# Gated scan: attention block by predicated copies instead of masked product and strided sum, state query on Pool

## The chip, the cores and the metric

The kernel runs on one core of one Trainium2 chip. The metric is the device time of one execution in microseconds (us). A core has TensorE (PE; its weight loads are shown as PEld), VectorE (DVE), ScalarE (ACT), Pool (POOL, also GpSimd) and SyncE (SP), each with its own queue of instructions; they meet only through semaphores.

## The reference, cut to what matters

The reference is a two-layer transformer: a gated linear attention layer (GLA), a latent attention layer, and a convolutional feed-forward layer behind each. The change lies in the scan of the GLA layer alone. It runs forward and backward over 256 context and 1024 latent tokens, in 4 heads of 128 key and 256 value columns, with the state of the context carried into the latent tokens:

```python
def step(s, inp):
    qc, kc, vc, gc = (t.astype(F32) for t in inp)
    g = jnp.cumsum(gc, axis=2)
    diff = g[:, :, :, None, :] - g[:, :, None, :, :]
    decay = jnp.exp(jnp.where(mask, diff, -jnp.inf))
    att = jnp.einsum('bhik,bhjk,bhijk->bhij', qc, kc, decay)
    o = jnp.einsum('bhij,bhjv->bhiv', att, vc) + jnp.einsum('bhik,bhkv->bhiv', qc * jnp.exp(g), s)
    g_last = g[:, :, -1:, :]
    s = s * jnp.exp(g_last[:, :, 0, :, None]) + jnp.einsum('bhjk,bhjv->bhkv', kc * jnp.exp(g_last - g), vc)
    return s, o
```

Here `gc` is the logarithm of the gate of each token and key column. The pair (i, j) of a chunk has its own decay for each of the 128 key columns, so `att` is no single matrix product.

## The kernel before

The scan (`gla_scan`, L624 to L961) works in chunks of 128 tokens, ten of them (`NT`), and in each in 8 units: u = 0 to 3 are the heads of the forward direction, u = 4 to 7 those of the backward direction, each direction at its own chunk. All is in float32.

**The attention block.** The 128 tokens of a chunk are halved seven times (`LEVELS`). Every pair of tokens (i, j), j before i, is parted by exactly one level, at the middle of one block of that level, and its decay is the product of the decay from j to the middle and from the middle to i. So a unit needs for each level one decayed query and one decayed key and one 128x128 product of them; the eighth product is that of the undecayed pair, for the diagonal. A mask of zeros and ones says for each of the eight products which cells belong to it; no cell belongs to two.

**One unit, engine by engine.** A unit's `e` (tile `decay`) has ten blocks (`NBLK`) of 128 columns: seven levels, the diagonal's (`DIAG`), the decay since the start of the chunk (`CUM`) and the decay to its end (`REST`).

- TensorE: `decay` (L731) makes the ten blocks' exponents with matmuls of the log gates and a constant matrix `tree`; `products` makes the eight level products into 1024 columns of PSUM (L741, the diagonal L745) and turns the key block for the state (L751); `output` (L759, L763, L766) makes the state's and the attention block's part of the output and the addition to the state. Its order in the body of a unit is: products(u), decay(u + 2), in units 2 and 6 the gate matmul of the next chunk (L721), output(u - 1).
- ScalarE: copies the turned key block (L843), then takes the exponential of the ten blocks of unit u + 2 into one of two buffers of `e` (L827); in some units it also works at the next chunk's gates.
- Pool: multiplies the key with all ten blocks of `e` (L701), as soon as `e` is there.
- VectorE: in each unit, in this order: `query(u + 1)` (L891, the query times seven blocks), `attention(u)` (L909: all eight products times the mask, out of PSUM into SBUF; L913: a reduce over the eight with stride 128 gives the attention block `att`), `update(u - 1)` (L921 adds to the output, L926 to the state), `query_state(u + 1)` (L900: the query times block `CUM`, for the state's part of the output; L903: the last column of `CUM` into `fade`, the factor of the state), and in six of the eight units one of three instructions on the gates of the next chunk (L871, L878, L883).

**What sets the order.** The instructions of each engine are written out in the order above, and a queue runs strictly in it. `products(u)` waits for both the decayed query and key of u and for L909 of u - 1, which frees the eight PSUM blocks. `decay(u + 2)` waits until ScalarE has read the exponents of unit u + 1. The exponential of unit u + 2 waits for the readers of the same buffer: key product, state query and fade of unit u. `steps` (L671) gives the chunks: three written out, a loop over six with registers for the chunk numbers, and the last written out.

The two parts of VectorE that the change touches:

```python
dve.tensor_tensor(masked[:, :], c.psf[:, TREE_PS:TREE_PS + LB], mask[:, d, :], ALU.mult)   # L909
dve.tensor_reduce(att[:, u % 2, :], masked[:, :].rearrange("p (b t) -> p t b", t=P), AX.X, ALU.add)  # L913
```

## Time and profile before

| | |
|---|---|
| time, median of 3 runs | 3864.23 us (3859.42 to 3868.66) |
| span of the profiled execution | 3862.2 us |
| busy over the span | PE 89%, DVE 59%, ACT 28%, POOL 30% |
| the scan, first to last masked product | 616.6 to 1054.9 us |
| mean granted TensorE clock | 0.955 of full speed |

The span is the time from the first to the last instruction of one profiled execution, and the only time that the profile gives of it; the runs' times are of executions without the profiler. The median of the runs lies 2.0 us above the span. The page of the profile gives the busy time of each engine over the whole span, while the change lies in about 12% of it, so that the views of that stretch tell more than the page does. Durations of one instruction are from its start to its end as the profiler saw them. On VectorE the next one can start up to 0.1 us before the end of the one in front, so that the distance from start to start is what an instruction costs in a row of them.

### The profile page before, as it was taken

The numbers are of one execution on the slowest core, as the hardware profiler recorded it, in microseconds if no ns is written. First come the engines' busy times: TensorE is split into PE (matmuls) and PEld (weight loads), VectorE is DVE, ScalarE is ACT, GpSimd is POOL, SyncE is SP. The second block draws the span as 40 slices with busy tenths as digits, with TensorE's granted clock in tenths as the row PEclk, the third lists the DMA queues.
The fourth block names the chain that finished last, engine by engine and source line by source line (L and its number), as shares of the span: only waits on it lengthen the run. The fifth ranks groups of instructions, "written<-read, shape, count | busy, mean of one in ns | idle before, by whom it ended". The sixth has DMA issues, their size and how long they took to land. (4 is left out here: it accounts for less than half of the span.)

```text
span 3862.2 us, 50367 instructions
## 1 busy us (share of the span) xinstructions
PE 3451.8 (89%) x18252; PEld 2829.4 (73%) x18252; DVE 2291.9 (59%) x2710; ACT 1065.4 (28%) x1412; POOL 1151.3 (30%) x588
## 2 busy tenths in 40 slices
PE   7898996888878999999999667888888879999998
PEld 2387995777666888888888446777776668888886
DVE  7810008999964566666666615655564356666666
ACT  5621113333333111111111323444443131111111
POOL 6822214555422222222222022212120333333331
PEclk9999998999989999999999888999999989999999
DMA  9602211000041111011010100000000211111111
GB/s 353 242 30 74 79 52 73 1 0 0 0 149 39 39 44 38 33 43 37 33 38 22 66 13 5 5 9 4 4 4 10 78 60 45 49 49 49 49 49 54
DMA packets 51599, 194.94 MB, mean 50 GB/s; under 512 B 6400, under 2 KB 18560, under 8 KB 47040
## 3 DMA queue, kind: packets, MB, share of 16 engines
q1 hardware_dynamic: 36112, 163.46, 12.1%
q10 hardware_dynamic: 15408, 30.42, 2.2%
q8 instruction: 51, 0.84, 0.1%
q14 instruction: 28, 0.23, 0.0%
HBM read 174.98 MB, written 18.87 MB: 50 GB/s over the span
## 5 line engine op out<-in xcount | busy, mean ns | idle before, releaser
L1269 DVE SCALAR_TENSOR_TENSOR resid<-ps,mod,resid 128x512 f32<-128x512 f32 (+1 forms) x880 | 601.9, 697 | 472.2 <-PE ps L1165 471.7
L1172 PE MATMUL ps<-hf_hi,up_hi 128*128 128x512 f32 (+1 forms) x1760 | 653.4, 371 | 31.0 <-DVE hf_lo L335 22.0
L1172 PE MATMUL ps<-hf_lo,up_hi 128*128 128x512 f32 (+1 forms) x1760 | 652.6, 371 | 0.0
L1172 PE MATMUL ps<-hf_hi,up_lo 128*128 128x512 f32 (+1 forms) x1760 | 650.7, 370 | 0.0
L1140 POOL TENSOR_SCALAR up_hi<-up_raw 128x1024 fp32r<-128x1024 f32 x88 | 94.4, 1073 | 1161.9 <-PE ps L1172 1100.7
L1172 PEld LDWEIGHTS ps<-hf_hi,up_hi 128*128 128x128 f32 x1760 | 335.0, 190 | 88.3 <-issue 34.3
L1172 PEld LDWEIGHTS ps<-hf_hi,up_lo 128*128 128x128 f32 x1760 | 334.4, 190 | 56.5
L1172 PEld LDWEIGHTS ps<-hf_lo,up_hi 128*128 128x128 f32 x1760 | 335.2, 190 | 51.4
L1165 PE MATMUL ps<-act_hi,dn_hi 128*128 128x512 f32 (+1 forms) x880 | 332.8, 378 | 18.4 <-DVE act_lo L1290 16.1
L1221 ACT ACTIVATE conv<-ps,conv_w 128x1280 f32<-128x1280 f32 (+1 forms) x88 | 115.5, 1313 | 803.7 <-PE ps L1172 803.4
L1165 PE MATMUL ps<-act_lo,dn_hi 128*128 128x512 f32 (+1 forms) x880 | 326.3, 371 | 0.0
L1165 PE MATMUL ps<-act_hi,dn_lo 128*128 128x512 f32 (+1 forms) x880 | 325.3, 370 | 0.0
L701 POOL TENSOR_TENSOR k_decayed<-decay,qk 128x1280 f32<-128x1280 f32 x80 | 233.5, 2919 | 228.6 <-ACT decay L827 207.0
L1864 DVE TENSOR_TENSOR pt_lo<-ps,pt_hi 128x512 fp32r<-128x512 f32 (+1 forms) x192 | 114.9, 598 | 204.9 <-ACT pt_hi L1767 204.4
L863 DVE MEMSET o<- 128x10240 f32 x1 | 8.6, 8592 | 367.0 <-issue 367.0
L1165 PEld LDWEIGHTS ps<-act_hi,dn_hi 128*128 128x128 f32 x880 | 166.1, 189 | 71.1 <-DVE resid L1269 20.9
L1143 POOL TENSOR_TENSOR up_lo<-up_raw,up_hi 128x1024 fp32r<-128x1024 f32 x88 | 213.3, 2424 | 7.3
L741 PE MATMUL ps<-q_decayed,k_decayed 128*128 128x128 f32 x1120 | 144.0, 281 | 59.3 <-DVE masked L909 57.9
L595 PE MATMUL ps<-wvr_hi,h_hi 128*128 128x256 f32 x640 | 182.2, 285 | 15.2 <-POOL wvr_lo L581 15.2
L741 PEld LDWEIGHTS ps<-q_decayed,k_decayed 128*128 128x128 f32 x1120 | 134.0, 193 | 83.1 <-issue 82.1
L1165 PEld LDWEIGHTS ps<-act_lo,dn_hi 128*128 128x128 f32 x880 | 166.6, 189 | 28.6
L1165 PEld LDWEIGHTS ps<-act_hi,dn_lo 128*128 128x128 f32 x880 | 166.2, 189 | 28.8
(232 smaller groups left out, 7582.5 us busy)
## 6 DMA issues: line engine op xcount, KB each, us to landing
adaw<-in_adaw SPq DMA_DIRECT2D x24, 2048.0 KB, 7.9
up_raw<-in_up SPq DMA_DIRECT2D x88, 512.0 KB, 3.3
dn_raw<-in_dn SPq DMA_DIRECT2D x44, 512.0 KB, 3.2
vr<-vr_out ACTq DMA_DIRECT2D x80, 128.0 KB, 1.9
wvr_raw<-in_wvr SPq DMA_DIRECT2D x8, 1024.0 KB, 5.1
x<-in_xT ACTq DMA_DIRECT2D x1, 5120.0 KB, 20.9
v<-vr SPq DMA_DIRECT2D x1, 5120.0 KB, 19.5
r<-vr ACTq DMA_DIRECT2D x10, 512.0 KB, 3.8
```

Source lines behind the costliest of these rows:

```text
L595: mm = pe.matmul(c.ps[:, u % RING, 0:W], a[:, k, t * P:(t + 1) * P], b[:, s, k, :], start=(k == 0 and a is h_hi and b is w_hi), stop=(k == ...
L701: pool.tensor_tensor(kd[u % 2][:, :].rearrange("p (b t) -> p b t", t=P), e[:, u % 2, :].rearrange("p (b t) -> p b t", t=P), qk[:, GH + h, ...
L741: pe.matmul(c.psf[:, TREE_PS + b * P:TREE_PS + (b + 1) * P], kd[u % 2][:, b * P:(b + 1) * P], qd[:, u % 2, b * P:(b + 1) * P], start=True, ...
L863: dve.memset(o[:, :, :], 0.0).then_inc(o_added, 1)
L1140: pool.tensor_scalar(up_hi[:, half, :, :], up_raw[:, half, :, :], 1.0, 1.0, ALU.mult, ALU.mult).then_inc(up_hi_set, 1)
L1143: pool.tensor_tensor(up_lo[:, half, :, :], up_raw[:, half, :, :], up_hi[:, half, :, :].bitcast(F32), ALU.subtract).then_inc(up_split, 1)
L1165: mm = pe.matmul(c.ps[:, 6 + j % 2, 0:w], a[:, s, m * P:(m + 1) * P], b[:, s, t:t + w], start=(a is dn_hi and b is act_hi), stop=(a is dn_lo))
L1172: mm = pe.matmul(c.psf[:, at:at + w], a[:, half, k, :], b[:, k, t:t + w], start=(k == 0 and a is up_hi and b is h_hi), stop=(k == KD - 1 a ...
L1221: act.activation(y[:, half, span], u(half), ACT.Identity, scale=cw[:, bass.ds(f * 8 + (half * 4 + 1), 1)], bias=cw[:, bass.ds(f * 8 + (hal ...
L1269: dve.scalar_tensor_tensor(resid[:, m, t:t + w], c.ps[:, 6 + j % 2, 0:w], c.mod[:, gate + m, cond[t]:cond[t] + 1], resid[:, m, t:t + w], A ...
L1864: dve.tensor_tensor(pt_lo[:, k0:k0 + w, at], c.psf[:, T_PS:T_PS + w * P].rearrange("p (k t) -> p k t", t=P), pt_hi[:, k0:k0 + w, at].bitca ...
```

## The change

The masked product and the reduce go. In their place VectorE issues four predicated copies per unit (`PICKS`, half of the eight product blocks), each over two neighbouring blocks of PSUM, 256 columns: where the mask's word isn't zero, the value is copied to `chosen`, a tile of two blocks for each direction, and elsewhere the old value stays. Each copy waits for the one before it. Since each cell belongs to one product, after the four copies each cell holds its value in one half or the other and zero in its other half; the zero is written once, at the start of the scan, and stays, since the masks are the same in all units of a direction. `attention_sum` adds the two halves to `att`.

`query_state` leaves VectorE. Its product is issued by Pool behind the unit's key product, after the wait for the output two units back; the copy of the last column is issued by ScalarE (`fading`) ahead of the exponential. The blocks of `e` change places, so that Pool's key product takes nine instead of ten. ScalarE's exponential now also waits for `q_set` of its buffer. VectorE's loop over six chunks is written out, so that all its ten chunks are.

```diff
@@ -40,8 +40,8 @@
 RANK = 16
 TAU = 16.0
 LEVELS = 7
-DIAG, CUM, REST = LEVELS, LEVELS + 1, LEVELS + 2
-NBLK = LEVELS + 3
+DIAG, REST, CUM = LEVELS, LEVELS + 1, LEVELS + 2
+NPAIR, NKEY, NBLK = LEVELS + 1, LEVELS + 2, LEVELS + 3
 
 MH, NOPE, ROPE = 8, 128, 64
 QK_W = NOPE + ROPE
@@ -634,9 +634,10 @@
 
 
     nc, U = c.nc, 2 * GH
-    LB = CUM * P
+    LB = NPAIR * P
     tree = c.at("tree", 141, [P, 2, NBLK * P], F32R)
-    mask = c.at("mask", 151, [P, 2, LB])
+    mask = c.at("mask", 151, [P, 2, (NPAIR) * P])
+    chosen = c.at("chosen", 205, [P, 2, 2, P])
     state = c.at("state", 159, [P, U, GDV])
     e = c.at("decay", 167, [P, 2, NBLK * P])
     w2 = c.at("w2", 177, [64, GH * GDK])
...
@@ -668,13 +670,18 @@
     def ends(s):
         return isinstance(s, int) and s == NT - 1
 
-    def steps(eng, body):
+    def steps(eng, body, unrolled=False):
 
 
         L = NT - 1
         body(eng, 0, (0, 1), (1, 0), None)
         body(eng, 1, (1, 0), (2, L), (0, 1))
         body(eng, 2, (2, L), (3, L - 1), (1, 0))
+        if unrolled:
+            for i in range(3, L):
+                body(eng, i, (i, L + 2 - i), (i + 1, L + 1 - i), (i - 1, L + 3 - i))
+            body(eng, L, (L, 2), None, (L - 1, 3))
+            return
         with eng.Fori(3, L, 1) as i:
             body(eng, i, (i, i * -1 + (L + 2)), (i + 1, i * -1 + (L + 1)), (i + (-1), i * -1 + (L + 3)))
         body(eng, L, (L, 2), None, (L - 1, 3))
@@ -700,9 +707,12 @@
                     pool.wait_ge(turned, s * U + (u + 1))
                     pool.tensor_tensor(
                         kd[u % 2][:, :].rearrange("p (b t) -> p b t", t=P),
-                        e[:, u % 2, :].rearrange("p (b t) -> p b t", t=P),
-                        qk[:, GH + h, bass.ds(chunk[d] * P, P)].unsqueeze(1).broadcast_to([P, NBLK, P]),
+                        e[:, u % 2, 0:NKEY * P].rearrange("p (b t) -> p b t", t=P),
+                        qk[:, GH + h, bass.ds(chunk[d] * P, P)].unsqueeze(1).broadcast_to([P, NKEY, P]),
                         ALU.mult).then_inc(k_set, 1)
+                    pool.wait_ge(o_done, s * U + (u + 1))
+                    pool.tensor_tensor(qs[:, u % 2, :], e[:, u % 2, CUM * P:NBLK * P],
+                                       qk[:, h, bass.ds(chunk[d] * P, P)], ALU.mult).then_inc(qs_set, 1)
             steps(pool, body)
 
         @block.tensor
@@ -736,7 +746,7 @@
                 d, h = divmod(u, GH)
                 pe.wait_ge(q_set, s * U + (u + 1))
                 pe.wait_ge(k_set, s * U + (u + 1))
-                pe.wait_ge(masked_set, s * U + u)
+                pe.wait_ge(picked, (s * U + u) * PICKS)
                 for b in range(LEVELS):
                     pe.matmul(c.psf[:, TREE_PS + b * P:TREE_PS + (b + 1) * P],
                               kd[u % 2][:, b * P:(b + 1) * P], qd[:, u % 2, b * P:(b + 1) * P],
@@ -748,7 +758,7 @@
                 pe.wait_ge(kt_set, s * U + u)
 
                 pe.wait_ge(gate_read, NT * 2 if ends(s) else s * 2 + (2 + (u > 2) + (u > 6)))
-                pe.transpose(c.psf[:, GATE_PS:GATE_PS + P], kd[u % 2][:, REST * P:NBLK * P],
+                pe.transpose(c.psf[:, GATE_PS:GATE_PS + P], kd[u % 2][:, REST * P:NKEY * P],
                              c.ident[:, :]).then_inc(turned, 1)
 
             def output(s, u, chunk):
@@ -793,6 +803,14 @@
         def _(act):
             act.preload_act_table_set("natural_log_exp_and_others")
 
+            def fading(s, u):
+
+                last = CUM * P + (P - 1 if u // GH == 0 else 0)
+                act.wait_ge(e_set, s * U + (u + 1))
+                act.wait_ge(s_set, s * U + (u + U - 3))
+                act.activation(fade[:, u % 4:u % 4 + 1], e[:, u % 2, last:last + 1], ACT.Copy
+                               ).then_inc(fade_set, 1)
+
             def gate_input(s, d, chunk):
                 q = 32 * d
                 if d or not begins(s):
@@ -822,8 +840,9 @@
                 act.wait_ge(e_done, s * U + (u + 1))
                 if not begins(s) or u >= 2:
                     act.wait_ge(qs_set, s * U + (u - 1))
+                    act.wait_ge(q_set, s * U + (u - 1))
+                    act.wait_ge(k_set, s * U + (u - 1))
                     act.wait_ge(fade_set, s * U + (u - 1))
-                    act.wait_ge(k_set, s * U + (u - 1))
                 act.activation(e[:, u % 2, :], c.psf[:, E_PS:E_PS + NBLK * P], ACT.Exp,
                                scale=1.0 / TAU).then_inc(e_set, 1)
 
@@ -842,6 +861,7 @@
                     act.wait_ge(ks_done, s * U + (u + 1))
                     act.activation(kt[:, u % 2, :], c.psf[:, GATE_PS:GATE_PS + P], ACT.Copy
                                    ).then_inc(kt_set, 1)
+                    fading(s, u)
                     if u + 2 < U:
                         decay(s, u + 2)
                     elif nxt:
@@ -861,6 +881,7 @@
         @block.vector
         def _(dve):
             dve.memset(o[:, :, :], 0.0).then_inc(o_added, 1)
+            dve.memset(chosen[:, :, :, :], 0.0).then_inc(cleared, 1)
             for u in range(U):
                 dve.memset(state[:, u, :], 0.0).then_inc(s_set, 1)
             dve.wait_ge(tree_set, 1)
@@ -893,25 +914,27 @@
                     e[:, u % 2, 0:LEVELS * P].rearrange("p (b t) -> p b t", t=P),
                     qc.unsqueeze(1).broadcast_to([P, LEVELS, P]), ALU.mult).then_inc(q_set, 1)
 
-            def query_state(s, u, chunk):
-                d, h = divmod(u, GH)
-                last = CUM * P + (P - 1 if d == 0 else 0)
-                dve.wait_ge(o_done, s * U + (u + 1))
-                dve.tensor_tensor(qs[:, u % 2, :], e[:, u % 2, CUM * P:REST * P],
-                                  qk[:, h, bass.ds(chunk[d] * P, P)], ALU.mult).then_inc(qs_set, 1)
-                dve.wait_ge(s_set, s * U + (u + U - 3))
-                dve.tensor_copy(fade[:, u % 4:u % 4 + 1], e[:, u % 2, last:last + 1]).then_inc(fade_set, 1)
-
             def attention(s, u):
+
                 d = u // GH
                 dve.wait_ge(tree_done, s * U + (u + 3))
                 dve.wait_ge(att_set, s * U + u)
-                dve.tensor_tensor(masked[:, :], c.psf[:, TREE_PS:TREE_PS + LB], mask[:, d, :],
-                                  ALU.mult).then_inc(masked_set, 1)
-                dve.wait_ge(masked_set, s * U + (u + 1))
+                for n in range(PICKS):
+                    if n:
+                        dve.wait_ge(picked, (s * U + u) * PICKS + n)
+                    at = (2 * n) * P
+                    dve.copy_predicated(
+                        chosen[:, d, :, :].rearrange("p b t -> p (b t)"),
+                        mask[:, d, 2 * n * P:2 * (n + 1) * P].bitcast(mybir.dt.int32),
+                        c.psf[:, TREE_PS + at:TREE_PS + at + 2 * P]).then_inc(picked, 1)
+
+            def attention_sum(s, u):
+
+                d = u // GH
+                dve.wait_ge(picked, (s * U + u) * PICKS + PICKS)
                 dve.wait_ge(o_done, s * U + (u + 1))
-                dve.tensor_reduce(att[:, u % 2, :], masked[:, :].rearrange("p (b t) -> p t b", t=P),
-                                  AX.X, ALU.add).then_inc(att_set, 1)
+                dve.tensor_tensor(att[:, u % 2, :], chosen[:, d, 0, :], chosen[:, d, 1, :], ALU.add
+                                  ).then_inc(att_set, 1)
 
             def update(s, u, chunk):
                 d, h = divmod(u, GH)
@@ -931,8 +954,8 @@
                 gate_negative(0, d)
                 gate_sum(0, d)
                 gate_low(0, d)
+            dve.wait_ge(cleared, 1)
             query(0, 0, (0, 1))
-            query_state(0, 0, (0, 1))
 
             def body(dve, s, chunk, nxt, prev):
                 for u in range(U):
@@ -941,14 +964,11 @@
                     elif nxt:
                         query(s + 1, 0, nxt)
                     attention(s, u)
+                    attention_sum(s, u)
                     if u:
                         update(s, u - 1, chunk)
                     elif prev:
                         update(s + (-1), U - 1, prev)
-                    if u + 1 < U:
-                        query_state(s, u + 1, chunk)
-                    elif nxt:
-                        query_state(s + 1, 0, nxt)
                     if nxt and u in (2, 6):
                         gate_negative(s + 1, u // 4)
                     if nxt and u in (3, 7):
@@ -957,7 +977,7 @@
                         gate_low(s + 1, 0)
                     if prev and u == 0:
                         gate_low(s, 1)
-            steps(dve, body)
+            steps(dve, body, unrolled=True)
             update(NT - 1, U - 1, (NT - 1, 2))
 
 
@@ -1958,7 +1978,7 @@
 
     t = np.arange(P)
     tree = np.zeros((2, P, NBLK, P), np.float32)
-    mask = np.zeros((2, P, CUM, P), np.float32)
+    mask = np.zeros((2, P, NPAIR, P), np.float32)
     for level in range(LEVELS):
         size = P >> level
         middle = t // size * size + size // 2 - 1
```

## Rows read from the trace of the kernel before

**Rows 1.** The page's part 1, busy time of the engines over the span.
```profile
PE 3451.8 (89%) x18252; PEld 2829.4 (73%) x18252; DVE 2291.9 (59%) x2710; ACT 1065.4 (28%) x1412; POOL 1151.3 (30%) x588
```

**Rows 2.** Windows: length, busy us (x instructions) of PE, PEld, DVE, ACT, POOL; clock; the scan.
```profile
610.00:1062.00 452.00, 387.56 (x2349) 322.95 (x2347) 446.91 (x613) 164.46 (x250) 232.42 (x80) 0.99 0.00 0
```

**Rows 3.** One source line: durations min/median/max in ns, first and last start.
```profile
L909 DVE TENSOR_TENSOR masked<-ps,mask x80: 1204/1216/1232, 616.6 to 1054.9; 128x1024 f32<-128x1024 f32 x80
```

**Rows 4.** Waits, 610 to 1065 us: us in total, times, longest.
```profile
PE ps L741 <- DVE masked L909: 57.9, 60, 2.4
```

**Rows 5.** Timeline: start us, us, engine, line, operation, idle before; one unit.
```profile
851.31 1.12 PE L721 MATMUL ps<-w,g_chunk 17*128 17x512 f32 x2
853.76 1.72 PE L741 MATMUL ps<-q_decayed,k_decayed 128*128 128x128 f32 x14
857.25 0.59 PE L763 MATMUL ps<-v,att 128*128 x2
857.54 1.22 DVE L909 TENSOR_TENSOR masked<-ps,mask 128x1024 f32<-128x1024 f32 x1
857.68 0.59 PE L766 MATMUL ps<-v,k_turned 128*128 x2
858.90 1.80 PE L741 MATMUL ps<-q_decayed,k_decayed 128*128 128x128 f32 x14 [0.62 <-DVE masked L909]
860.68 0.42 DVE L921 TENSOR_TENSOR o<-ps,o 128x256 f32 x1
861.40 0.29 DVE L900 TENSOR_TENSOR q_for_state<-decay,qk 128x128 f32<-128x128 f32 x1
861.67 0.69 DVE L878 SCALAR_TENSOR_TENSOR lg<-gate,gate_log 128x512 f32<-128x512 f32 x1
862.25 1.24 ACT L827 ACTIVATE decay<-ps 128x1280 f32<-128x1280 f32 x1 [0.90 <-PE ps L731]
862.27 1.09 DVE L891 TENSOR_TENSOR q_decayed<-decay,qk 128x896 f32<-128x896 f32 x1
863.27 1.22 DVE L909 TENSOR_TENSOR masked<-ps,mask 128x1024 f32<-128x1024 f32 x1
863.66 2.90 POOL L701 TENSOR_TENSOR k_decayed<-decay,qk 128x1280 f32<-128x1280 f32 x1 [2.31 <-ACT decay L827]
864.52 1.97 DVE L913 TENSOR_REDUCE att<-masked 128x128 f32<-128x1024 f32 x1
1045.73 1.21 DVE L909 TENSOR_TENSOR masked<-ps,mask 128x1024 f32<-128x1024 f32 x1
1050.84 1.22 DVE L909 TENSOR_TENSOR masked<-ps,mask 128x1024 f32<-128x1024 f32 x1
```

**Rows 6.** Timeline, the first units of the scan.
```profile
608.94 6.72 POOL L701 TENSOR_TENSOR k_decayed<-decay,qk 128x1280 f32<-128x1280 f32 x2 [21.48 <-issue]
609.84 2.99 DVE L900 TENSOR_TENSOR q_for_state<-decay,qk 128x128 f32<-128x128 f32 x1
612.82 3.79 DVE L891 TENSOR_TENSOR q_decayed<-decay,qk 128x896 f32<-128x896 f32 x1
```

**Rows 7.** Timeline of the modulation stage, Pool and VectorE.
```profile
32.10 0.61 POOL L182 TENSOR_TENSOR x_sq<-x 128x256 f32<-128x256 f32 x1 [30.19 <-DMA x<-in_xT]
41.16 5.91 DVE L239 TENSOR_TENSOR adaw_lo<-adaw,adaw_hi 128x2048 fp32r<-128x2048 f32 x2
42.38 2.54 POOL L182 TENSOR_TENSOR x_sq<-x 128x256 f32<-128x256 f32 x1
```

**Rows 8.** Lines by form: busy us, mean ns; nearest to the new instructions.
```profile
L921 DVE TENSOR_TENSOR o<-ps,o 128x256 f32<-128x256 f32 x32 | 13.3, 416 | 1.2 <-PE ps L763 1.2
L1558 POOL TENSOR_TENSOR wuk_lo<-wukv,wuk_hi 128x128 fp32r<-128x128 f32 x8 | 3.7, 461 | 0.7
L1741 ACT ACTIVATE stats<-stats 128x4 f32<-128x4 f32 x16 | 3.3, 206 | 0.5
```

More of the change, by code:

```diff
@@ L649, in gla_scan @@
     lg_lo = c.at("lg_lo", 191, [P, 2, GH * GDK], F32R)
-    qd = c.at("q_decayed", 195, [P, 2, LB])
+    qd = c.at("q_decayed", 195, [P, 2, LEVELS * P])
     qs = c.at("q_for_state", 203, [P, 2, P])
-    masked = c.at("masked", 204, [P, LB])
-    kd = [c.at("k_decayed0", 208, [P, NBLK * P]), c.at("k_decayed1", 218, [P, NBLK * P])]
+    kd = [c.at("k_decayed0", 208, [P, NKEY * P]), c.at("k_decayed1", 218, [P, NKEY * P])]
     g1s = c.at("g1_chunk", 19.25, [64, P])
@@ L657, in gla_scan @@
     (small, v_in, tree_set, g1_copied, gate_done, gate_read, neg_set, exp_set, log_set, lg_set, lgh_set,
-     lg_split, e_done, e_set, q_set, qs_set, fade_set, k_set, tree_done, turned, kt_set, masked_set, att_set,
+     lg_split, e_done, e_set, q_set, qs_set, fade_set, k_set, tree_done, turned, kt_set, cleared, picked, att_set,
      o_done, o_added, ks_done, s_set) = c.sems(
@@ L661, in gla_scan @@
         "log_set", "lg_set", "lgh_set", "lg_split", "e_done", "e_set", "q_set", "qs_set", "fade_set", "k_set",
-        "tree_done", "turned", "kt_set", "masked_set", "att_set", "o_done", "o_added", "ks_done", "s_set")
+        "tree_done", "turned", "kt_set", "cleared", "picked",
+        "att_set", "o_done", "o_added", "ks_done", "s_set")
+    PICKS = (NPAIR) // 2
     E_PS, TREE_PS, O_PS, KS_PS, GATE_PS = 0, 3 * BANK, 5 * BANK, 6 * BANK, 7 * BANK
```

## The prediction

> **What bounds the kernel now.** I read the page first: VectorE is busy 59% of the span and TensorE 89% [rows 1], which says nothing of the one stage that the change touches. So next the stretch of the gated scan in the windows view: there VectorE is busy 446.9 of 452.0 us and TensorE 387.6 [rows 2]. The masked product starts 80 times from 616.6 to 1054.9 us [rows 3]: 438.3/79 = 5.55 us for one unit (one head and direction of one chunk). The waits of the scan agree: TensorE idles 57.9 us for the masked product [rows 4].
>
> The timeline then gives one unit. VectorE goes from masked product to masked product in 863.27 - 857.54 = 5.73 us where a gate instruction stands in the unit, and in 1050.84 - 1045.73 = 5.11 where none does [rows 5]; a chunk of eight units has six gate instructions, so 6 x 5.73 + 2 x 5.11 = 44.6 us, 5.57 a unit, which agrees with the 5.55 over all. Its steps from start to start [rows 5]: masked product 1.25, reduce 1.90, output and state 0.72 (860.68 to 861.40), query for the state and fade 0.27 (861.40 to 861.67), gate 0.60, query 1.00; sum 5.74.
>
> **A second thing to see is how VectorE and Pool meet.** At 608.94 Pool's key product starts; the 128-column query product on VectorE starts at 609.84 and lasts 2.99 us [rows 6], against 0.29 at 861.40 [rows 5]. At 612.82 the 896-column query takes 3.79 us for 1.09 and ends at 616.61, 0.95 after Pool's second product (608.94 + 6.72 = 615.66): its columns stream only once Pool is done. It goes the other way too: Pool's squares of 256 columns take 0.61 us alone and 2.54 beside VectorE's products of two SBUF tiles [rows 7]. So a VectorE product with both inputs in SBUF and a Pool product exclude each other, whole instructions long, and each hands over to the one already waiting (at 609.84 Pool, which waited since 608.94, went first). The masked product, whose one input is in PSUM, and the reduce, which has one input, are not held: at 863.27 and 864.52 they lie across Pool's product of 863.66 to 866.56 and last 1.22 and 1.97 [rows 5]; the masked product's longest of 80 is 1.232 [rows 3]. The kernel before fits around this: Pool's 2.9 us fall just under these 3.15 us of masked product and reduce.
>
> **The change, part by part.** *Picks.* Out go masked product and reduce, 3.15 us. In come four predicated copies of 256 columns from PSUM, each waiting for the last. The trace has no predicated copy. The nearest row is the 256-column add from PSUM, 0.41 us [rows 8]; the wait costs 0.03 (masked product 1.22 long, next start 1.25 on), so 0.445 a pick, 3 x 0.445 + 0.41 = 1.75 us. Bounds: below, a quarter of the masked product, 0.31, as if only columns counted; above, the reduce's 1.92 ns a column and a fixed 0.15, 0.64 + 0.03 = 0.67. I take 0.445, since the operands lie in the same memories.
> The Trainium skill (VectorE: DVE Perf Modes, "The TRN2 errata") gives 120 + columns cycles at 0.96 GHz for a source in PSUM, an estimate of 0.39 us a pick; its rule to minimise the count of operations speaks against four in place of two. The sum by it would be some 9 us lower than mine.
> *The sum of the two halves* is a product of two SBUF tiles of 128 columns: 0.28 us like the state query, but exclusive with Pool.
> *The state query* leaves VectorE, with the fade 0.27, and goes to Pool. Bounds: 0.29 (a tenth of the key product) and 0.61 (256 columns, rows 7); I take the 128-column product, 0.46 [rows 8]. Pool's key product falls from ten blocks to nine, 2.91 x 0.9 = 2.62. The new instruction waits for the output two units back, and the next key product is queued behind it. ScalarE's exponential, which waits for it too, comes a unit and more later.
> *The fade* is on ScalarE a copy of about 0.2 us [rows 8] ahead of the exponential, which has 0.90 us of idle there [rows 5]: nothing. The unrolled loop of VectorE issues the same instructions: nothing, for the two rows of 5.11 are from the last chunk, which is unrolled already, and with them the mean over all units comes out. The memset of 512 columns falls in the start of the stage.
>
> **The new cycle.** Take the start of a unit's products on TensorE, S. From it, by rows 5: exponential starts 862.25 - 858.90 = 3.35, Pool may start 4.76 (863.66). The output of the unit before is done at S + 4.15 (857.25 + 0.59 - 853.76, and 0.07 that a start which waited takes more, by eye), so Pool's state query runs S + 4.32 to 4.78 and the key product of the unit two on from S + 4.85 to K = S + 7.47.
> VectorE on time would end its picks near S + 3.8 (products about 2.0, picks 1.75), sum, output, and the state update (TensorE's last product ends at S + 4.58) at S + 4.99, and only then start its query or its gate instruction. Pool has taken the turn at 4.85. The query waits until K, the next picks follow behind it, and TensorE's next but one products wait for these picks. From then VectorE is late: its picks end after S + 4.85, so that already the sum falls into Pool's product and waits until K. Behind it stand, in order, output, state, gate, query and the next picks, on which TensorE waits: 0.07 + 0.72 + 1.00 + 1.75 = 3.54, and 0.60 with a gate. The loop over two units is 0.13 (VectorE to TensorE, 858.76 to 858.90) + 7.47 + 3.54 = 11.14 us, or 11.74: 5.57 or 5.87 a unit. The cover that the reduce gave is gone; what is removed from VectorE comes back as waiting for Pool.
> Unit by unit over a chunk, the picks end at the time of two units before + 11.14, or + 11.74 where the unit between has a gate (units 0, 2, 3, 4, 6, 7). With -5.7 and 0 for the last two of the chunk before: unit 0 ends at 6.0, unit 1 at 11.7, unit 2 at 17.2. In units 2 and 6 TensorE's gate matmuls put output and Pool about 1.1 us later (851.31, 1.12 us) [rows 5]: the sum escapes, the gate instruction at 18.1 does not, since the key product has begun at 18.0 and ends at 20.6; it ends 0.5 later, then 1.00 and 1.75: unit 3 at 23.9. There the state query waits for VectorE's query until 22.2, the key product ends at 25.35, + 4.14: unit 4 at 29.5. Unit 5 at 35.6 (TensorE starts unit 4 at 24.0), unit 6 at 40.6, units 7 and 0 as 3 and 4: 47.6 and 53.2. A chunk is 53.2 - 6.0 = 47.2 or 47.6 - 0 = 47.6: 47.4 us against 44.6. Nine such chunks: +25.2. The last has no gates: 8 x (5.57 - 5.11) = +3.7. Together +29 on 3862.2 us of profile; the median of the runs shown is 2.0 above the profile, so 3893 us.
> The Trainium skill (SBUF — State Buffer, "Who interferes with whom") states this as a rule: one port pair is shared, a VectorE instruction with two SBUF inputs or a Pool instruction holds it to its end and the other fully blocks, and `tensor_reduce` never contends. That the reduce is spared, rows 5 bear out. It speaks against this change, as it trades a spared instruction for one that is not, and adds a holder. By a count of columns alone the change would come out as rival one.
>
> **Rivals.** *One: VectorE gets its turn first, or the exclusion doesn't bind.* Then VectorE needs 5.74 - 3.15 - 0.27 + 1.78 + 0.21 (the sum's step) = 4.31 us and TensorE is the bound: unstalled it goes from 853.76 to 857.68 + 0.43 = 4.35, plus 1.12 in two of eight units, 37.0 us a chunk. 9 x 7.6 + 8 x 0.76 = 74 less: 3791. For it: Pool's turn is won by 0.14 us only (4.85 to 4.99). Against: six of eight units have a gate instruction, which lets Pool in behind it, and VectorE once late doesn't return.
> *Two: only the sum slips in ahead of Pool*, the query still waits. The loop is 0.13 + 7.47 + 0.93 + 1.75 = 10.28, and 0.57 with a gate: 5.14 or 5.43, a chunk 42.9, 9 x 1.7 = 15 less: 3849. Against: it needs picks done by S + 4.8 in each unit while units are 5.1 apart.
> *Three: the picks read their old destination as a second SBUF input* and are held by Pool as well. The last two of four then come behind K, too, 0.89 us on the loop, 0.45 a unit, +36 on the forecast: 3929. The masked product with a mask in SBUF is not held; nothing shows the destination's part.
>
> **Chances.** Forecast 64%, its own range 3864 (picks 0.31: -22; state query 0.29: -7) to 3935 (picks 0.67: +36; state query 0.61: +6). Rival one 16%, two 12%, three 4%, others between 4%. The range 3840 to 3945 takes in rivals two and three and leaves out one. What can be told from no change is 0.2%, 7.7 us: faster 0.28 (one, two), same 0.07, slower 0.65 (forecast without its low end, and three).
>
> **What would show it.** Right: VectorE's sum, gate and query lines with means far above 0.28, 0.69 and 1.09; Pool's key product near 2.62 and starting about 4.85 us after the products; starts of a unit's products 5.6 to 5.9 apart; TensorE idle ahead of its products for picks, more than 57.9 us. Wrong: sum at 0.28 and query at 1.09 in most units with TensorE idle under 20 us (rival one); picks other than 0.41 change the size, not the sign.

## The result, and the profile after

| | before | after |
|---|---|---|
| time, median | 3862.5 us (4 runs, 3859.4 to 3868.7) | 3890.2 us (4 runs, 3885.2 to 3895.3) |
| ratio to before | | 1.0072 [1.0057, 1.0086] |
| span of the profiled execution | 3862.2 us | 3893.5 us |
| memset of `o` to the last state update | 578.2 to 1060.9: 482.7 us | 571.9 to 1084.1: 512.2 us |

The change costs 27.7 us. The profiled execution is the slowest of its four, so that its scan, 29.5 us longer, is a little more than the median shows. It is one of the runs of the table: its time is 3895.3 us at a span of 3893.5, and the other runs after have the same distance of 1.7 to 1.8 us between the two, so that this is an offset of every run and not the difference of executions with and without the profiler. The other stages of the program differ by -6 and +8 us between the two profiles; nothing in them was changed. Chunks are counted from 0 to 9 here. The trace also shows that VectorE and Pool don't meet through semaphores alone, which is what the rest is about.

The page's part 1 for the kernel after (before: [rows 1]) shows VectorE as busy as before in all, and Pool with 80 instructions more:

```profile
PE 3461.1 (89%) x18252; PEld 2838.5 (73%) x18252; DVE 2295.5 (59%) x2791; ACT 1073.6 (28%) x1492; POOL 1170.1 (30%) x668
```

Windows over the scan, columns as in [rows 2]: VectorE is again busy for nearly the whole stretch, TensorE for 388 of 470 us where it was 388 of 452. The second row is one stretch in which TensorE's granted clock fell to 0.93.

```profile
610.00:1080.00 470.00, 387.68 (x2322) 323.29 (x2321) 447.45 (x686) 170.30 (x328) 242.39 (x157) 0.98 0.00 1
750.00:850.00 100.00, 83.49 (x473) 70.30 (x472) 94.39 (x143) 35.53 (x69) 49.85 (x32) 0.93 0.00 0
```

Three source lines, columns as in [rows 3]. The 320 picks lie within 0.03 us of each other. The sum of the two halves is 0.29 us where nothing holds it, and 1.23 in the median. So VectorE is busy in the page and still at a standstill: a held instruction counts as busy.

```profile
L936 DVE TENSOR_TENSOR att<-chosen x80: 291/1227/2215, 611.8 to 1080.7; 128x128 f32<-128x128 f32 x80
L926 DVE COPY_PREDICATED chosen<-mask,ps x320: 427/443/452, 609.9 to 1080.2; 128x256 f32<-128x256 int32 x160
L892 DVE SCALAR_TENSOR_TENSOR gate_log<-gate x20: 685/2914/3165, 593.8 to 1032.2; 128x512 f32<-128x512 f32 x20
```

Waits of the scan, 606 to 1095 us (before: [rows 4], 57.9 us): TensorE now waits 81.3 us for the picks.

```profile
PE ps L751 <- DVE chosen L926: 81.3, 56, 2.1
POOL q_for_state L714 <- PE ps L773: 219.4, 77, 6.1
```

Lines by form over 606 to 1092 us, columns as in [rows 8]:

```profile
L708 POOL TENSOR_TENSOR k_decayed<-decay,qk 128x1152 f32<-128x1152 f32 x80 | 213.4, 2667 | 25.3 <-issue 22.4 <-ACT decay L846 2.9
L926 DVE COPY_PREDICATED chosen<-mask,ps 128x256 f32<-128x256 int32 x320 | 141.2, 441 | 12.1 <-PE ps L755 3.9
L912 DVE TENSOR_TENSOR q_decayed<-decay,qk 128x896 f32<-128x896 f32 x79 | 89.1, 1128 | 3.8 <-ACT decay L846 3.8
L714 POOL TENSOR_TENSOR q_for_state<-decay,qk 128x128 f32<-128x128 f32 x80 | 39.6, 496 | 219.4 <-PE ps L773 219.4
L904 DVE TENSOR_TENSOR lg_lo<-lg,lg_hi 128x512 fp32r<-128x512 f32 x18 | 18.7, 1038 | 0.0
L811 ACT ACTIVATE fade<-decay 128x1 f32<-128x1 f32 x80 | 15.6, 195 | 0.2
L899 DVE SCALAR_TENSOR_TENSOR lg<-gate,gate_log 128x512 f32<-128x512 f32 x18 | 12.2, 679 | 0.0
```

The timeline of two units, columns as in [rows 5]; they follow the stretch at the lower clock. At 852.70 Pool takes its turn; the gate instruction starts at 853.07 and, 0.68 us long where it is alone, ends at 855.90, 0.55 after Pool's end (855.35). The query and the picks stand behind it, and TensorE idles 1.86 us until 858.75. In the next unit Pool is in from 857.19 to 859.81, and the sum, started at 858.73, ends at 859.97 instead of after 0.29.

```profile
851.66 0.29 DVE L936 TENSOR_TENSOR att<-chosen 128x128 f32<-128x128 f32 x1
852.29 0.46 POOL L714 TENSOR_TENSOR q_for_state<-decay,qk 128x128 f32<-128x128 f32 x1 [4.94 <-PE ps L773]
852.38 1.73 PE L751 MATMUL ps<-q_decayed,k_decayed 128*128 128x128 f32 x14
852.70 2.65 POOL L708 TENSOR_TENSOR k_decayed<-decay,qk 128x1152 f32<-128x1152 f32 x1
853.07 2.83 DVE L904 TENSOR_TENSOR lg_lo<-lg,lg_hi 128x512 fp32r<-128x512 f32 x1
855.83 1.08 DVE L912 TENSOR_TENSOR q_decayed<-decay,qk 128x896 f32<-128x896 f32 x1
856.83 1.86 DVE L926 COPY_PREDICATED chosen<-mask,ps 128x256 f32<-128x256 int32 x4
857.19 2.62 POOL L708 TENSOR_TENSOR k_decayed<-decay,qk 128x1152 f32<-128x1152 f32 x1
858.73 1.24 DVE L936 TENSOR_TENSOR att<-chosen 128x128 f32<-128x128 f32 x1
858.75 1.83 PE L751 MATMUL ps<-q_decayed,k_decayed 128*128 128x128 f32 x14 [1.86 <-DVE chosen L926]
```

These two units are not the usual ones. The instruction of L904 is held in 3 of 18 cases (starts 802.3, 828.3 and 853.1 us) and takes 0.68 us in the others. In an undisturbed chunk Pool has its turn before the sum of unit 0 or 4, so that the sum is held and the gate instruction behind it is free:

```profile
899.60 2.63 POOL L708 TENSOR_TENSOR k_decayed<-decay,qk 128x1152 f32<-128x1152 f32 x1
900.18 2.19 DVE L936 TENSOR_TENSOR att<-chosen 128x128 f32<-128x128 f32 x1
903.02 0.68 DVE L904 TENSOR_TENSOR lg_lo<-lg,lg_hi 128x512 fp32r<-128x512 f32 x1
```

From sum to sum, units 1 to 7 of an undisturbed chunk (chunk 6, at full clock) and unit 0 of the next take 6.34, 4.77, 7.29, 5.38, 6.35, 4.78, 7.50 and 5.38 us: 47.8, against 44.6 before.

### The profile page after: what moved, and what is told of

Its sections match the earlier page's. It is cut to its first block and busy times, and to the rows that moved or that the text cites. A ratio compares the mean times of both kernels' runs of the same rounds, so it can differ in the third digit from the quotient of the medians.

```text
span 3893.5 us, 50531 instructions
## 1 busy us (share of the span) xinstructions
PE 3461.1 (89%) x18252; PEld 2838.5 (73%) x18252; DVE 2295.5 (59%) x2791; ACT 1073.6 (28%) x1492; POOL 1170.1 (30%) x668
## 3 DMA queue, kind: packets, MB, share of 16 engines
q8 instruction: 69, 1.13, 0.1%
## 5 line engine op out<-in xcount | busy, mean ns | idle before, releaser
L751 PE MATMUL ps<-q_decayed,k_decayed 128*128 128x128 f32 x1120 | 148.1, 285 | 82.9 <-DVE chosen L926 81.3
L708 POOL TENSOR_TENSOR k_decayed<-decay,qk 128x1152 f32<-128x1152 f32 x80 | 213.4, 2667 | 25.3 <-issue 22.4
```

The costliest lines, as they stand in the source:

```text
L708: pool.tensor_tensor(kd[u % 2][:, :].rearrange("p (b t) -> p b t", t=P), e[:, u % 2, 0:NKEY * P].rearrange("p (b t) -> p b t", t=P), qk[:, ...
L751: pe.matmul(c.psf[:, TREE_PS + b * P:TREE_PS + (b + 1) * P], kd[u % 2][:, b * P:(b + 1) * P], qd[:, u % 2, b * P:(b + 1) * P], start=True, ...
```

## The experiments

My theory is that of the forecast: VectorE and Pool exclude each other, and since the change VectorE comes second. Against it stand that the picks or the state query on Pool are themselves dearer than what they replace, and that nothing but the number of columns on VectorE counts. Edits are of the kernel after, if not said otherwise; times are medians, ratios are to the kernel before.

**picks_alone.** The state query and the fade stay on VectorE as before; Pool has only the key product of nine blocks.

```diff
-                    pool.wait_ge(o_done, s * U + (u + 1))
-                    pool.tensor_tensor(qs[:, u % 2, :], e[:, u % 2, CUM * P:NBLK * P], ...
...
-                    fading(s, u)
...
+                    if u + 1 < U:
+                        query_state(s, u + 1, chunk)     # VectorE, behind update
...
```

> The picks and the sum of the halves as in the changed kernel, state query and fade back on VectorE, Pool with the nine-block key product alone. Theory A (VectorE's two-SBUF instructions and Pool's key product exclude each other, and the picks took away the cover): the loop of two units is 0.13 + 7.38 + 0.07 + 0.72 + 0.27 + 1.00 + 1.87 = 11.44, 12.04 with a gate; a chunk about 48.2, as slow as the changed kernel: 3885 to 3898 us. Rival B (the slowdown comes from the state query on Pool, which makes the key product wait for the output; the picks by themselves save VectorE time): VectorE's own steps are 5.74 - 3.15 + 1.90 + 0.21 = 4.70, so TensorE and VectorE end near 4.7 a unit: 3790 to 3810 us.

Measured 3894.6 us, 1.0087 [1.0073, 1.0101]. The picks and their sum carry the whole loss; the move of the state query is not its cause. Without the state query on Pool the sum is held even longer, on average 1.54 us from 620 to 1000 us, since Pool starts as soon as the exponential is there; the state query is held in some units too:

```profile
L941 DVE TENSOR_TENSOR att<-chosen 128x128 f32<-128x128 f32 x64 | 98.8, 1544 | 2.2
L917 DVE TENSOR_TENSOR q_for_state<-decay,qk 128x128 f32<-128x128 f32 x64 | 26.0, 407 | 0.0
```

**query_alone.** Masked product and reduce as before, the state query on Pool, the fade on ScalarE, VectorE's loop written out.

> Masked product and reduce as before; state query on Pool, fade on ScalarE, VectorE's loop written out. Theory A: VectorE's steps fall to 4.87 and 5.47; only in the units with TensorE's gate matmul the key product comes 1.1 late and holds the gate instruction up by about 0.5; a chunk 43.7 against 44.6: about 9 less than before, 3853 us, range 3845 to 3860. Rival B (Pool's state query does the harm): slower than before, 3870 to 3890. Rival C (no exclusion, a count of VectorE's steps): 20 less, 3842.

Measured 3863.8 us, 1.0004 [0.9995, 1.0013]: no change, where I had expected 3853. Units without a held gate instruction take 4.85 and 5.45 us, as expected. But units 2 and 6 take 6.5 to 6.9 us: the output comes late behind the gate matmul, so Pool's state query (870.02) and the key product queued behind it (870.64) do too, and the gate instruction runs into that: 2.09 us for 0.68. I had put this at 0.5 us; it takes back all that the move gives.

```profile
870.02 0.46 POOL L714 TENSOR_TENSOR q_for_state<-decay,qk 128x128 f32<-128x128 f32 x1 [3.64 <-PE ps L773]
870.64 2.65 POOL L708 TENSOR_TENSOR k_decayed<-decay,qk 128x1152 f32<-128x1152 f32 x1 [0.16 <-issue]
871.75 2.09 DVE L891 SCALAR_TENSOR_TENSOR gate_log<-gate 128x512 f32<-128x512 f32 x1
```

**loop_written_out.** The kernel before, only with `steps(dve, body, unrolled=True)`.

> The kernel before with nothing but VectorE's loop written out. The prediction put this at nothing: 3862 us within 4. Rival: fetching ten bodies costs what the instruction queue's transfers show (69 packets in the changed kernel, 51 before): 5 to 15 more.

Measured 3861.5 us, 1.0001 [0.9992, 1.0010]: the zero of the prediction holds.

**sum_as_reduce.** The sum of the halves as an instruction with one SBUF input.

```diff
-                dve.tensor_tensor(att[:, u % 2, :], chosen[:, d, 0, :], chosen[:, d, 1, :], ALU.add
+                dve.tensor_reduce(att[:, u % 2, :], chosen[:, d, :, :].rearrange("p b t -> p t b"), AX.X, ALU.add
```

> The changed kernel with the sum of the two halves as a reduce over 2 x 128 elements of one SBUF tile, in place of a product of two tiles: one SBUF input in place of two, and a longer instruction (0.29 to about 0.6 us). Theory A: the reduce is never held; output and state update run under Pool's product, only gate and query wait: the loop through the even units falls from 11.86 to 10.97 in units 0 and 4 and is the same in 2 and 6; a chunk some 1.6 shorter, with the last chunk 18 less than the changed kernel: 3872 us, range 3862 to 3880. Rival C (VectorE pays by its own durations): 80 x 0.35 = 28 more: 3918. Rival D (the late sum costs nothing, since it waits where VectorE would wait anyway): 3890, no change.

Measured 3887.6 us, 1.0069 [1.0055, 1.0083]. The reduce is never held. The turn that the sum no longer loses is lost by the gate instruction behind it, L904, with 2.52 us on average from 620 to 1000 us where the kernel after has 1.08; `gate_log` stays at 2.92. Only chunks 1 to 3 (45.7 to 45.9 us, expected 46.2) gain. From 793 us on the chunks take 47.2 to 50.6, with TensorE's clock at 0.91 from 850 to 950. The profiled execution is the fastest of its five, 6.5 us below their median.

```profile
L892 DVE SCALAR_TENSOR_TENSOR gate_log<-gate 128x512 f32<-128x512 f32 x16 | 46.7, 2921 | 0.0
L904 DVE TENSOR_TENSOR lg_lo<-lg,lg_hi 128x512 fp32r<-128x512 f32 x16 | 40.3, 2517 | 0.0
L936 DVE TENSOR_REDUCE att<-chosen 128x128 f32<-128x256 f32 x65 | 27.6, 424 | 2.2
```

**keys_in_two.** Pool's key product in two instructions, of five and four blocks, so that VectorE can get in between.

```diff
+                    for b0, b1 in ((0, 5), (5, NKEY)):
```

> The changed kernel with Pool's key product in two instructions, five and four blocks. Theory A: whatever VectorE has pending gets its turn after at most 1.5 us instead of 2.65, so the sum is through at the half and output and state update run under the second half; Pool's work grows by some 0.3 us a unit. About 15 less than the changed kernel, 3875 us, range 3860 to 3885. Rival C (VectorE pays by its own durations, Pool's holding is no matter): 3890 or more, since Pool's work only grows.

Measured 3887.6 us, 1.0072 [1.0059, 1.0085], expected 3875. The sum falls to 0.87 us on average, but the query rises to 1.54: the second half takes the next turn, and again the waiting moves. Chunks 1 and 2 take 46.0 us, chunks 3 to 8 47.7 to 50.7 at a clock of 0.96 from 620 to 1000. These six are the ones that Pool, TensorE and ScalarE take from their loop with registers, but they are also the ones at the lower clock: in chunk 3 the first three units are 0.2 us longer together, then the clock stands at 0.50 from 770.9 to 774.0 us, and the unit behind that takes 6.97 us for 5.47. The run doesn't part the two.

**update_before_sum.** The output and the state first, then the sum.

```diff
                     attention(s, u)
-                    attention_sum(s, u)
                     ... update ...
+                    attention_sum(s, u)
```

> The changed kernel with the output and state update of the unit before issued ahead of the sum of the halves; no instruction more or less. Theory A: 0.72 us of VectorE's work that needs no turn moves under Pool's product; the loop is 11.14 in place of 11.86 in units 0 and 4, and in units 2 and 6, where the sum escaped before, it is now held (12.3 for 12.1): a chunk 46.9 against 47.8, last chunk 3 less: about 11 less, 3879 us, range 3868 to 3886. Rival C (VectorE pays by its own durations): no change, 3890.

Measured 3910.6 us, 1.0124 [1.0109, 1.0140]: slower, where I expected a gain over the kernel after. In the row of 884.55 the update now waits for TensorE's output, and that is just when Pool goes: the sum behind it is held for a whole product. The gate instruction and the query behind it are free, but TensorE idles some 2 us in every other unit, and its clock is 0.91 from 850 to 950. How much of the 20 us over the kernel after is the clock's, the run doesn't part.

```profile
884.55 0.42 DVE L944 TENSOR_TENSOR o<-ps,o 128x256 f32<-128x256 f32 x1 [0.96 <-PE ps L773]
885.10 2.65 POOL L708 TENSOR_TENSOR k_decayed<-decay,qk 128x1152 f32<-128x1152 f32 x1
885.38 2.52 DVE L936 TENSOR_TENSOR att<-chosen 128x128 f32<-128x128 f32 x1
887.82 0.68 DVE L904 TENSOR_TENSOR lg_lo<-lg,lg_hi 128x512 fp32r<-128x512 f32 x1
```

**change_and_one_wait.** The direct test of who goes first: nothing but one wait, which makes Pool start behind VectorE's query of the same unit.

```diff
                     pool.wait_ge(turned, s * U + (u + 1))
+                    pool.wait_ge(q_set, s * U + (u + 1))
                     pool.tensor_tensor(kd ...
```

> The changed kernel with a single wait more: Pool's key product of a unit waits for VectorE's query of that unit, everything else in its order. Theory A (the loss is the order of turns, not the exclusion's length): from the start of a query, Pool's product ends at 3.9, the picks lie under it, sum 4.05, output and state update 4.7, gate 5.3: 4.75 or 5.3 us a unit, about 1 more in each of the two units with TensorE's gate; a chunk 43.3: 3847 us, range 3835 to 3860, faster than the kernel before. If one wait without the new order is no help, since Pool starts later by the length of a query: 3885 or more.

Measured 3853.3 us, 0.9977 [0.9969, 0.9986]. No work is removed, Pool is held back, and the kernel is 37 us faster than after and 9 faster than before (expected 3847). The wait costs Pool 145.6 us from 620 to 1000, and Pool has them to spare. The gate instructions and the query are at 0.68 and 1.08 again; Pool's product falls on the picks, which it doesn't hold, and holds only the sum that follows them.

```profile
L913 DVE TENSOR_TENSOR q_decayed<-decay,qk 128x896 f32<-128x896 f32 x70 | 75.6, 1080 | 0.0
L937 DVE TENSOR_TENSOR att<-chosen 128x128 f32<-128x128 f32 x70 | 74.6, 1066 | 2.4
L893 DVE SCALAR_TENSOR_TENSOR gate_log<-gate 128x512 f32<-128x512 f32 x18 | 12.3, 684 | 0.0
```
```profile
854.66 0.68 DVE L905 TENSOR_TENSOR lg_lo<-lg,lg_hi 128x512 fp32r<-128x512 f32 x1
855.27 1.08 DVE L913 TENSOR_TENSOR q_decayed<-decay,qk 128x896 f32<-128x896 f32 x1
856.27 1.88 DVE L927 COPY_PREDICATED chosen<-mask,ps 128x256 f32<-128x256 int32 x4
856.60 2.64 POOL L709 TENSOR_TENSOR k_decayed<-decay,qk 128x1152 f32<-128x1152 f32 x1 [2.27 <-DVE q_decayed L913]
858.18 1.21 DVE L937 TENSOR_TENSOR att<-chosen 128x128 f32<-128x128 f32 x1
```

**query_first.** The same wait, and an order of VectorE made for it: what Pool doesn't hold stands right behind the query. The state query is on VectorE again.

```diff
                     query(s, u + 1, chunk)
+                    update(s, u - 2, chunk)
                     attention(s, u)
                     attention_sum(s, u)
-                    update(s, u - 1, chunk)
+                    query_state(s, u + 1, chunk)
...
```

> A new order around the picks: VectorE issues query(u + 1), update(u - 2), picks(u), sum(u), state query(u + 1), gate; the state query is back on VectorE, the fade stays on ScalarE; Pool's key product of a unit also waits for VectorE's query of that unit, so that VectorE always has the first turn and then works at what needs no turn (update 0.72, picks 1.90) while Pool has its 2.65. Theory A: from the start of a query, 1.08 query, 0.17 and 2.65 Pool, then sum 0.15, state query 0.21, gate 0.60: about 4.9 a unit, 4.3 without gate, where TensorE's own 4.35 and 1.12 for its gates take over; a chunk near 38.5 against 44.6 before, the last 35: 3812 us, range 3800 to 3830. If the order of turns is not the cause (rival C), nothing is won beyond what the shorter VectorE work gives in the changed kernel, and it stays near 3890; if the longer wait of Pool's product (it starts 1.1 us later) starves TensorE: 3860 or more.

Measured 3830.8 us, 0.9927 [0.9914, 0.9939]; expected 3812. The sum is at 0.44 us on average. A chunk takes 42.3 us instead of the expected 38.5, for two waits from 620 to 1000 us that I hadn't counted: the state query for the output behind the gate matmul (units 2 and 6), and a gate instruction for ScalarE's logarithm (units 3 and 7).

```profile
DVE q_for_state L918 <- PE ps L771: 20.9, 18, 1.2
DVE lg L897 <- ACT gate_log L829: 13.8, 18, 0.9
```

**query_first_unforced.** The same order without Pool's wait.

> As the kernel with the new order, without Pool's wait for the query: whoever comes first has the turn. Theory A: where VectorE already stands waiting for the exponential it wins (0.03 against 0.17 us after ScalarE), where the gate instruction makes it late Pool wins and query and picks wait 2.65 us: between 3815 and 3875 us, slower than the forced order by over 5 us. If a forced turn is worth nothing: equal.

Measured 3889.2 us, 1.0071 [1.0058, 1.0084]. One wait is worth 58 us here: without it the sum is at 1.55 us on average again.

**query_first_masked.** The order and the wait of query_first, but with masked product and reduce.

> The kernel query_first with masked product and reduce of the kernel before in place of picks and sum: what the forced turn and the new order are worth without the picks. Theory A: 1.00 + 0.72 + 3.15 + 0.21 = 5.08, 5.68 with a gate: a chunk 44.2, 3858 us, range 3850 to 3864; so the picks are worth about 27 us once the order lets them. Rival (the order alone is what gained): equal to query_first, 3831.

Measured 3853.6 us, 0.9973 [0.9962, 0.9985]. Under this order the picks are worth 23 us (3853.6 to 3830.8), of the 27 expected; under the old order they cost 26 with the state query on Pool (query_alone to after, 3863.8 to 3890.2) and 32 without (before to picks_alone, 3862.5 to 3894.6). From before to this kernel it is 9 us, for the order and the forced turn together with what it shares with the kernel after: fade on ScalarE, nine blocks for Pool, VectorE's loop written out. The order by itself was not run.

**query_first_gates_later.** query_first with two of the gate instructions one unit later, so that ScalarE's logarithm is there.

```diff
-                    if nxt and u in (3, 7):
-                        gate_sum(s + 1, u // 4)
                     if nxt and u == 4:
-                        gate_low(s + 1, 0)
+                        gate_sum(s + 1, 0)
                     if prev and u == 0:
-                        gate_low(s, 1)
+                        gate_sum(s, 1)
+                    if nxt and u == 5:
+                        gate_low(s + 1, 0)
+                    if prev and u == 1:
+                        gate_low(s, 1)
```

> The kernel query_first with VectorE's gate instructions one unit later (sum of the gates in units 4 and 0 in place of 3 and 7, low part in 5 and 1 in place of 4 and 0), so that the sum no longer waits 0.76 to 0.9 us for ScalarE's logarithm and two gate instructions never stand behind one another's wait. Units 3 and 7 fall from 5.73 to 4.4, others rise to 4.9 at most: a chunk 40.1 against 42.3: 20 less, 3811 us, range 3805 to 3822. If TensorE or Pool's chain is the bound in those units: under 5 less.

Measured 3808.3 us, 0.9860 [0.9845, 0.9876], 54 us under the kernel before and 82 under the one after. A chunk takes 38.6 to 40.0 us, and TensorE bounds the stage: busy 369.6 of 380 us, at full clock.

```profile
620.00:1000.00 380.00, 369.55 (x2286) 313.29 (x2284) 351.49 (x753) 168.92 (x321) 204.98 (x77) 1.00 0.00 1
```

## Why the prediction was right

It forecast 3893 us and +29; measured are 3890.2 and +27.7. By its steps:

- **The picks.** 0.441 us each and about 0.47 from start to start for the forecast 0.41 and 0.445, four of them 1.86 to 1.90 for 1.75. Rival three is refuted: the longest of 320 is 0.452 us, most of them beside Pool's product, so they aren't held for their old destination.
- **The sum is exclusive with Pool** and starts inside its product: mean 1.14 us for 0.28. It escapes in units 2 and 6 (0.29 us), as forecast, and in those two alone rival two holds; in units 0 and 4 it takes 2.2 us, in the odd ones 1.2.
- **Pool.** Key product 2.62 to 2.66 in 75 of 80 (2.62); it begins 4.81 us after the products (852.38 to 857.19; forecast 4.85); the state query 0.46 where it is alone, 0.50 on average (0.46). Beside masked product and reduce the move of the state query gives nothing (query_alone), since what it frees goes to the gate instructions of units 2 and 6; beside the picks it gives 4 us (picks_alone to after, 3894.6 to 3890.2).
- **Fade and loop.** 0.195 us on ScalarE, with no one waiting for it; loop_written_out 1.0001.
- **The chunk.** 47.5 to 47.8 us for 47.4 in six of nine; unit by unit 6.3, 4.8, 7.3, 5.4, 6.4, 4.8, 7.5, 5.4 for 5.7, 5.5, 6.7, 5.6, 6.1, 5.0, 7.0, 5.6. Units of the last chunk, without gates, 5.5 for 5.57.
- **The total** agrees better than its parts, which is luck. From sum to sum the profile gives +28.3 us over the nine chunks for the forecast +25.2, and +2.0 over the last for +3.7. The first chunk is only 0.2 us longer (46.2 for 46.0), since VectorE comes late only in the course of it; chunks 4 and 5 are 5.8 and 3.8 longer (50.5 and 48.5), and the other six 3.1 on average, for the 2.8 of each. Two slips in the working are small beside this: units 7 and 0 "as 3 and 4" would be 47.3 and 52.9 and not 47.6 and 53.2, which takes 3 us off the total, and rival one's terms give 3790 and not 3791.
- **The signs.** TensorE waits 81 us for picks (over 57.9). Its products start 5.4 to 6.6 us apart in an undisturbed chunk, 5.97 on average, for 5.6 to 5.9. One sign was wrong: the query was to be far above 1.09 us, and is 1.13. What is held is the instruction that starts first after Pool's turn began, the sum or the gate instruction (2.92 us for `gate_log`); the query behind them finds Pool done. The sum of the waiting is the same, its place isn't. Nor is each gate instruction held: line 899 is at 0.68, line 904 in 15 of 18 cases.

That the order of turns is the cause, and not the count of columns, is shown by change_and_one_wait and by query_first with and without its wait: the same instructions, one wait more, 37 and 58 us less. Making one held instruction immune or Pool's shorter gave 3 us each (sum_as_reduce and keys_in_two, 3887.6 for 3890.2), with a clock of 0.97 and 0.96 from 620 to 1000 us where the kernel after has 0.98. The Trainium skill (SBUF — State Buffer, "Who interferes with whom") gives the rule on which this rests, that a VectorE instruction with two SBUF inputs and a Pool instruction block each other for their whole length and one with a single SBUF input is spared; the runs agree: the small reduce takes 0.424 us on average beside Pool, and the picks, with the mask in SBUF and the values in PSUM, are spared as well.

Rival one was wrong of this kernel and nearly right of its work: with VectorE first and its order made for that, the scan does become TensorE's, at 38.6 to 40.0 us a chunk for the rival's 37.0, and 3808 us for its 3791.

**What the forecast lacked** is the clock. The chunk of 50.5 us lies in the stretch from 801 to 852 us, where it was granted 0.90. Over chunks of 47.8 it and the one of 48.5 behind it cost 3.4 us in the profile. The trace shows how it starts: the clock is 1.00 from 753 to 795 us and 0.50 from 795.7 to 799.0, and the products that run there take 3.25 us for 1.83.

```profile
795.49 3.25 PE L751 MATMUL ps<-q_decayed,k_decayed 128*128 128x128 f32 x14 [2.10 <-DVE chosen L926]
```

The picks behind them wait, the next sum comes through in 0.29 us, and from 802.3 us on the gate instruction of L904 is held in its place; that unit takes 6.79 us for 6.35. So the fall of the clock comes first and the changed order of turns after it. In sum_as_reduce chunks 1 to 3 came out at the expected 46 and those behind them, at the lower clock, 1.3 to 4.7 us longer, some 12 us in that profile. There too the clock is 1.00 from 793 to 812 us and 0.50 from 812.5 to 815.8, inside a unit that takes 5.15 us for 4.57, and the next takes 7.29 for 6.26. What such a kernel takes with the clock held at full was tested by no run, and why the clock fell is open: TensorE had idled 2.10 us ahead of these products, but it idles 1.7 to 2.1 us ahead of many others (0.7 to 2.1 us in every second unit), at full clock as well.

## What to carry to other kernels

An instruction that a shared port spares can be worth more than a shorter one that it doesn't: it is the cover under which the other engine's long instruction fits. Before replacing it, write down for each instruction whether it needs the shared turn, and who stands where when the turn is given; the busy time of an engine hides this, since held instructions count as busy. Where one engine has slack and the other has TensorE waiting for it, make the one with slack wait for the other's last contended instruction, so that its turn falls on spared work: one wait took 37 us off a stage of 512.

## What the hardware showed that was not expected

- TensorE's granted clock (levels 2.4 and 1.2 GHz) was 1.00 of full speed from 620 to 1000 us in before (TensorE busy 329.1 of 380 us), in the four fastest kernels and in loop_written_out, query_alone (328.4) and query_first_unforced (322.5), but also in picks_alone, where it is busy least (310.9); it was 0.98 in after (313.5), 0.97 in sum_as_reduce (322.2), 0.96 in keys_in_two (321.2) and 0.94 in update_before_sum (319.9). The total of idle time doesn't order them; what does is open.
- Chunks 3 to 8, in which every engine but VectorE runs a loop with registers, are longer than chunks 1 and 2 in most kernels: before 44.6 and 44.7 us, query_alone 44.6 and 45.0, query_first 41.6 and 42.3, change_and_one_wait 43.0 and 43.9, query_first_gates_later 38.8 and 39.7, keys_in_two 46.0 and 47.9. It is not so in all: query_first_masked has 43.9 us in both, and picks_alone has 47.8 and 47.9 in chunks 1 and 2, 48.0 in chunk 3 and 47.3 to 47.4 in chunks 4 to 8. In change_and_one_wait the rows show the delay: Pool's product starts 0.17 us after the end of the query in chunks 0 to 2 and 9 and 0.26 to 0.30 in chunks 3 to 8, and where TensorE's products wait for Pool they start 0.10 and 0.24 us after its end. Pool's queue has one register instruction (FUSED_REGOPS) ahead of each key product in those six chunks alone, 48 from 736.0 to 992.8 us. The delays are enough for the 0.9 us a chunk there, and the zero of loop_written_out is VectorE's alone; but no kernel with Pool's or TensorE's loop written out was run, so that the loop as the cause is argued and not shown.
- Instructions of the form scalar_tensor_tensor with two SBUF inputs are held as the tensor_tensor is: `gate_log` 2.92 us on average, up to 3.17, for 0.68.
- A predicated copy of 256 columns from PSUM with its mask in SBUF takes 0.44 us, much as the add from PSUM of that size (0.42), and leaves Pool's product as long as it was (change_and_one_wait: 2.62 to 2.66 us with the picks beside it).
